# A routed-expert kernel on eight cores: gathering the first expert tile by other products, and moving one weight load behind the eighth store

## The chip, the cores and the metric

The kernel runs on all 8 cores of one Trainium2 chip. Each core computes one sample of the batch with its own copy of the weights; the cores share nothing but the memory. The metric is the device time of the slowest core in microseconds. Cores 0 to 3 lie on one die (die 0), cores 4 to 7 on the other (die 1).

## The reference

Two layers of a diffusion backbone over 2048 latent tokens and 256 context tokens, `D_MODEL` = 1024. Each layer is a mixer (latent attention, convolution, 2-D Fourier mixing, one output projection, gated residual) and a channel mixer; layer 0's is a dense SwiGLU, layer 1's is routed:

```python
def _moe_swiglu(h, router_w, wg, wu, wd):     # top-2-of-8 experts, D_FF = 2816
    t = h.reshape(b * s, d)
    logits = (t @ router_w).astype(jnp.float32)
    top_v, top_i = lax.top_k(logits, TOP_K)
    w = jax.nn.softmax(top_v, axis=-1)
    gates = jnp.einsum('nk,nke->ne', w, jax.nn.one_hot(top_i, N_EXPERTS, dtype=jnp.float32)).astype(h.dtype)
    out = jnp.zeros_like(t)
    for e in range(N_EXPERTS):
        out = out + gates[:, e:e + 1] * _swiglu(t, wg[e], wu[e], wd[e])
```

The change touches only the passage from layer 1's output projection through the router to the first expert tile.

## The kernel before, in words

**The router passage.** After attention of layer 1, TensorE runs the output projection in 4 blocks of 512 tokens (8 groups of 4 products each, `out_group`), and from the second block on one router step `router(st)` behind each group; 8 more follow alone. There are 32 steps, two for each tile of 128 tokens: four transposes by `identf` (line 907) into one of three PSUM banks, and eight small products for the logits. ScalarE copies the bank to half of `xrow[tt % 3]`, three f32 buffers of 128x1024. When both halves of a tile are there, the SP queue stores the buffer to `out` (line 2292), VectorE scales it (`norm_out`), and GpSimd adds the shift and writes `hrow[:, tt]` in bf16. The copy of tile tt waits for the store of tile tt-3 (`S["ox0..2"]`), and step st on TensorE waits for the copy of step st-3.

**The DMA queues.** All of the SP queue's transfers run in order on one hardware queue (q1 in the profile); GpSimd's run on q0. In this passage q0 still carries the casts of expert weights (`cast`, line 2034: f32 in memory to bf16 in memory), 144 transfers that are spread over the whole kernel. On SP stand, in this order: the table `iota`; `preload(0)`, the first chunk of the first expert's weights (3 MB into `wb[0]`); the 16 stores, with `preload(1)` ahead of the 13th; then `preload(2)` to `preload(5)`; then `load_h(0)` and `load_h(1)`.

**Dispatch.** VectorE works out the two experts of each token and their slots. GpSimd then scatters the rows of `hrow` to a list in memory, `hs`, with 32 indirect DMAs (line 2178). `load_h(t)` reads tile t of the list, 128 rows, into `hld`, and waits for all scatters. From `hld` TensorE makes the transposed tile `hTt` (`prep_h`), 8 products against the identity.

**The first tile.** Tile 0 doesn't wait for the list: its 128 rows are picked out of `hrow`, which is in SBUF. `oh0[:, t, :]` is a one-hot matrix, 128 tokens by 128 slots. For each of 8 slices of 128 channels 16 products accumulate `hrow` slice (as weights) against `oh0` (as moving operand, 128 columns), which gives the tile transposed, 128 products in all. ScalarE copies them to `hTt[0]`. `bcast("m")` (16 small products, paced by VectorE) follows on TensorE.

**The experts.** 39 tiles of 6 chunks each: gate and up products, SiLU on ScalarE, a product on VectorE, and down products one chunk behind. `prep_h(t+1)` stands near the end of tile t on TensorE.

Of the kernel before, what the change touches and what calls it, by code (L numbers as in the profile page):

```python
# [7 lines left out]
BF16 = mybir.dt.bfloat16  # L8
# [7 lines left out]
D = 1024  # L16
# [347 lines left out]
def pe_program(K):  # L364
    nc, S, ps = K.nc, K.S, K.ps
    pe = Eng(nc.tensor)
    cb, identf = K.cb, K.identf

    def mm(o, w, x, start, stop):
        return nc.tensor.matmul(o, lhsT=w, rhs=x, start=start, stop=stop)  # L370
# [4 lines left out]
    identb = cb[:, 0:128]  # L375
# [97 lines left out]
    for n in range(8):  # L473
        pe.wait_ge(S["xin%d" % (n % 4)], n)
        for half in range(2):
            if n >= 3:
                pe.wait_ge(S["xact"] if half else S["xdve"], n - 3)
            for q in range(4):
                dc = half * 4 + q
# [15 lines left out]
    for l in range(2):  # L495
# [14 lines left out]
        for u in (1, 0, 2, 3, 4, 5, 6, 7, 8, 9, 10, 11):  # L510
            c0, M = PCOLS[u]
            for dc in range(8):
                x = mm(ps[0:M, 6, 4 * u:4 * u + 4], w_in[:, dc, c0:c0 + M], K.shb[:, dc, :], u == 1 and dc == 0, u == 11 and dc == 7)
# [129 lines left out]
        for kc in range(2):  # L643
            x = mm(ps[0:1, 5, kc * 128:(kc + 1) * 128], K.uT[:, kc, SEQ // 2:SEQ // 2 + 1], cb[:, 352:480], True, True)
        x.then_inc(*S["pe_step"].tick("a1p", l))
        ntc = 8 if last else 10
        for tc in range(ntc):
# [3 lines left out]
            for kc in range(2):  # L651
                o = ps[:, bk, kc * 256:(kc + 1) * 256]
                if tc < 8:
                    s0 = tc % 4 * 256 + tc // 4
                    mm(o, K.uT[:, kc, s0:s0 + 255:2], ccsc, True, False)
                    x = mm(o, K.uTr[:, kc, s0:s0 + 255:2], ccns, False, True)
                else:
                    x = mm(o, K.uT[:, kc, SEQ + (tc - 8) * 128:SEQ + (tc - 7) * 128], ccsc, True, True)
# [5 lines left out]
        for g in range(CG):  # L664
# [7 lines left out]
            for dd in range(CD):  # L672
                x = mm(ps[:, g % 5, 0:nw], K.wt[:, g, dd, :], K.xp[:, g, dd:dd + nw], dd == 0, dd == CD - 1)
# [7 lines left out]
            if g == 7:  # L681
                pe.wait_ge(S["act_step"], "a1k", l)
                for c in range(2):
# [3 lines left out]
                    for sc in range(4):  # L687
                        x = mm(ps[:, 5, 2 + c:3 + c], AB[:, 4 + sc, c * 256 + 128:c * 256 + 256], altcol, sc == 0, sc == 3)
# [10 lines left out]
        for sb in range(2):  # L699
            for c in range(2):  # L700
# [5 lines left out]
                for sc in range(8):  # L706
                    x = mm(ps[:, FB[sb * 2 + c][1], :], AB[:, half(sb, sc), c * 256 + 128:c * 256 + 256], K.dft[0][:, sc, :], sc == 0, sc == 7)
# [8 lines left out]
        if not last:  # L716
            pe.wait_ge(S["d256"], 0)
            for c in range(2):
# [5 lines left out]
                for sc in range(2):  # L724
                    mm(ps[:, bk, 0:256], AB[:, 8 + sc, c * 256:c * 256 + 128], K.d256[:, sc, 0:256], sc == 0, False)
                    x = mm(ps[:, bk, 0:256], AB[:, 8 + sc, c * 256 + 128:c * 256 + 256], K.d256[:, sc, 256:512], False, sc == 1)
# [22 lines left out]
        units, at, tail = att_plan(l)  # L749
# [5 lines left out]
        for t in range(len(its) + 2):  # L755
            if last and t == 7 * per:
# [4 lines left out]
                for dc in range(8):  # L761
                    x = mm(ps[:, 7, 0:NE], K.rc[:, 128:256], K.rws[:, dc, :], dc == 0, dc == 7)
                x.then_inc(*S["pe_step"].tick("csp", 0))
            if t < len(its):
# [10 lines left out]
                for i in range(max(1, nq // 512)):  # L775
                    x = mm(ps[:, 2 + 2 * (t % 2) + i, 0:w], K.kp[pp][:, h % 2, j * 128:(j + 1) * 128],
                           K.qp[pp][:, h % 2, q0 + i * 512:q0 + i * 512 + w], True, True)
# [6 lines left out]
                if last and 0 <= c < 16:  # L784

                    name, half, q = "gs"[c // 8], c % 8 // 4, c % 4
# [6 lines left out]
            for u in sums.get(t, ()):  # L793
# [3 lines left out]
                for i in range(max(1, nq // 512)):  # L797
# [3 lines left out]
                    for q in range(nt):  # L801
                        x = mm(ps[:, i, q * 65:(q + 1) * 65], K.pt[slot[u]][:, (4 * i + q) * 128:(4 * i + q + 1) * 128], K.va[pp][:, j, h % 2, :],
                               ki == 0 and q == 0, ki == nk - 1 and q == nt - 1)
# [31 lines left out]
        for jb, (c0, ncg) in enumerate(FGRP):  # L835
            wg, wu, wd = K.wrv(jb, ncg)
            pe.wait_ge(S["wr%d" % (jb % 2)], jb, 1)
            for bi in range(6):
                if bi < 5:
                    (src, tb0, t0s, n, j) = blocks(0)[bi]  # L840
                    h0 = tb0 + t0s
                    for i in range(ncg):
# [5 lines left out]
                        for dc in range(8):  # L848
                            if jb == 0 and i == 0:
                                pe.wait_ge(S["hb"], 0, "f", bi, dc)  # L850
                            x = mm(ps[:, bg, 0:n], wg[:, dc, i * 128:(i + 1) * 128], K.hT[:, dc, h0:h0 + n], dc == 0, dc == 7)
# [4 lines left out]
                        for dc in range(8):  # L856
                            x = mm(ps[:, bu, 0:n], wu[:, dc, i * 128:(i + 1) * 128], K.hT[:, dc, h0:h0 + n], dc == 0, dc == 7)
# [83 lines left out]
    pe.wait_ge(S["hr"], 14)  # L941
    pe.wait_ge(S["dve_step"], "oh0", 0)
    for half in range(2):
        for q in range(4):
            dc = half * 4 + q
            for t_ in range(16):
                x = mm(ps[:, 4 + half, q * 128:(q + 1) * 128], K.hrow[:, t_, dc * 128:(dc + 1) * 128], K.oh0[:, t_, :], t_ == 0, t_ == 15)
        x.then_inc(*S["pe_step"].tick("hp", 0, half))
    bcast("m", lambda half: pe.wait_ge(S["dve_step"], "lg", 0) if half else None)

# [58 lines left out]
def act_program(K):  # L1009
    nc, S, ps = K.nc, K.S, K.ps  # L1010
    ac = Eng(nc.scalar)
# [373 lines left out]
    def prep_h(t):  # L1385
        for half in range(2):
            ac.wait_ge(S["pe_step"], "hp", t, half)
            if t >= 2:
                ac.wait_ge(S["mu"], (t - 2) * NCH + NCH - 1)
            copy(K.hTt[t % 2][:, half * 4:half * 4 + 4, :],  # L1390
                 ps[:, 4 + 2 * (t % 2) + half, :].rearrange("p (q t) -> p q t", q=4)).then_inc(*S["hT"].tick(t, half))

    prep_h(0)
    for half in range(2):
        bcast("m", K.mbc, half)
# [814 lines left out]
def sp_program(K):  # L2210
# [65 lines left out]
    def preload(c):  # L2276
        if c < 5:
            d(out=K.wb[c][:, 0:12288], in_=K.wsc_d[c * 128:(c + 1) * 128, :]).then_inc(*S["wp%d" % c].tick(by=16))
        else:
            d(out=K.wb[c][:, 0:6144], in_=K.wsl_d[0:128, :]).then_inc(*S["wp%d" % c].tick(by=16))  # L2280
# [2 lines left out]
    sp.wait_ge(S["pv"], 1, len(att_iters(1)) - 1)  # L2283
    sp.wait_ge(S["up"], 1, att_plan(1)[2][0] - 1)
    d(out=K.iota[:, :], in_=K.iota_d).then_inc(*S["rconst"].tick(1, by=16))
    preload(0)
    for tt_ in range(16):
        if tt_ == 12:
            sp.wait_ge(S["opa"], 1, 31)
            preload(1)  # L2290
        sp.wait_ge(S["xr"], 2 * tt_ + 1)
        d(out=K.out_d[tt_ * 128:(tt_ + 1) * 128, :], in_=K.xrow[tt_ % 3][:, :]).then_inc(*S["ox%d" % (tt_ % 3)].tick(tt_, by=16))
# [43 lines left out]
def setup(nc, known):  # L2336
# [24 lines left out]
    def at(off, name, shape, dt):  # L2361
        assert off + int(np.prod(shape[1:])) * ES[dt] <= 212832, name
        return nc.alloc_sbuf_tensor_at(name, list(shape), dt, offset=SB_LO + off)
# [161 lines left out]
    def routing(name, shape, dt=F32):  # L2525
        nonlocal o
        nb = (int(np.prod(shape[1:])) * ES[dt] + 31) // 32 * 32
        if o < F + 118528 and o + nb > F + 116992:
# [16 lines left out]
    K.wb = [at(a, "wb%d_s" % c, [128, 12288 if c < 5 else 6144], BF16)  # L2545
            for c, a in enumerate((F + 87296, F + 45568, 0, 24576, 49152, F + 33280))]
    K.oh0 = at(F + 82432, "oh0", [128, 16, TS], BF16)
    K.aT = [at(F + 74240 + 2048 * i, "aT%d" % i, [128, 4, TS], BF16) for i in range(2)]
    K.sg = [at(F + 82432 + 2048 * i, "sg%d" % i, [128, 4 * TS], F32) for i in range(2)]
    K.hld = [at(77248 + 2080 * i, "hld%d_s" % i, [128, NS, HROW], BF16) for i in range(2)]  # L2550
# [46 lines left out]
```

## Time and profile before

| what | value |
|---|---|
| device time, median of 3 runs | 3249.78 us |
| lowest and highest of the 3 | 3207.69 and 3368.91 us |
| the profiled execution's own device time | 3224.83 us |
| its span (core 0, the slowest) | 3223.6 us |
| spans of the eight cores | 3166.7 to 3223.6 us |
| TensorE matmul busy on core 0 | 2817.3 us, 87% |
| VectorE, ScalarE, GpSimd busy | 39%, 39%, 15% |
| bytes moved by DMA on core 0 | 418.12 MB, mean 130 GB/s |

The profiled execution is one run with its own time; 1.2 us of it lie outside the span. A share of busy time is an average over the whole kernel; the passage that the change touches lies between 1809 and 2025 us of the span on core 0. Times in rows are microseconds from the first instruction of the core.

### The profile page before, as it was taken

What the parts mean: (1) busy time and instruction counts of PE and PEld (TensorE: products, weight loads), DVE (VectorE), ACT (ScalarE), POOL (GpSimd) and SP (SyncE); (2) the same over time, 40 slices, a digit from 0 to 9 for tenths busy, and PEclk for the clock granted to TensorE, in tenths of its full rate; (3) what the DMA queues carried; (4) which work ended last, traced back from release to release, by engine and by line L of the source; (5) the groups of instructions that cost most, each with busy time, mean ns of one, the idle gap of its engine ahead of it and who ended that gap; (6) DMA issues with size and microseconds to landing.
All of it is one profiled execution on the core that took longest, in us unless ns stands there. A gap on an engine that the chain in (4) does not pass through costs nothing.

```text
span 3223.6 us, 72885 instructions; the slowest of 8 cores (3166.7 to 3223.6 us)
## 1 busy us (share of the span) xinstructions
PE 2817.3 (87%) x29031; PEld 1934.7 (60%) x29389; DVE 1244.7 (39%) x2490; ACT 1245.2 (39%) x1782; POOL 484.6 (15%) x540
## 2 busy tenths in 40 slices
PE   4887888889999998868888674999999998999998
PEld 2454555444455553435555464878778887787787
DVE  1568655156334446667552241212222221221122
ACT  2556889973111114557999540111111111111111
POOL 0001000010000000010000034222222222222221
PEclk8999989999999999989999966999999999999999
DMA  9878999999899879979999976162671456715311
GB/s 204 135 128 98 114 111 110 115 121 129 129 148 156 123 115 114 110 117 116 111 110 110 140 197 220 31 239 42 229 243 25 116 174 220 239 30 169 97 32 21
DMA packets 139210, 418.12 MB, mean 130 GB/s; under 512 B 46400, under 2 KB 83008, under 8 KB 115136
## 3 DMA queue, kind: packets, MB, share of 16 engines
q0 software_dynamic: 96272, 343.86, 65.8%
q1 hardware_dynamic: 39152, 67.90, 6.9%
q8 instruction: 240, 3.93, 0.5%
q10 hardware_dynamic: 3456, 1.68, 0.2%
q14 instruction: 90, 0.74, 0.1%
HBM read 1090.05 MB, written 187.20 MB: 396 GB/s over the span
## 4 chain that ended last, share of the span: by engine, by line
PE 62%; ACT 13%; DMA 10%; issue 8%; DVE 5%; SPq 0%; ACTq 0%; another core or an unknown queue 0%; DVEq 0%; POOL 0%; POOLq 0%
PE psall L370 61%; ACT pt L1015 10%; DMA wb_s<-wsc,wix 5%; DMA out<-xrow 2%; DMA xin<-x 1%; DVE xT L1423 1%; DMA wb_s<-wsl,wil 1%; DMA xp<-yd 1%; DMA mixd<-og 1%; ACT L1015 0%; ACT og L1015 0%; SPq L2243 0%; PE psall L907 0%; ACTq L201 0%
## 5 line engine op out<-in xcount | busy, mean ns | idle before, releaser
L370 PE MATMUL psall<-hTt,wb_s 128*128 128x128 bf16 x13728 | 822.9, 221 | 46.1 <-DMA wb_s<-wsc,wix 44.9
L370 PEld LDWEIGHTS psall<-hTt,wb_s 128*128 128x128 bf16 x13728 | 801.6, 99 | 96.7 <-issue 55.6
L1015 ACT ACTIVATE pt<-psall,rk 128x1024 bf16<-128x1024 f32 (+1 forms) x592 | 602.0, 1096 | 49.4 <-PE psall L370 47.1
L1415 DVE TENSOR_TENSOR aT<-sg,psall 128x512 bf16<-128x512 f32 x234 | 150.5, 643 | 910.2 <-PE psall L370 906.7
L1015 ACT ACTIVATE sg<-psall 128x512 f32<-128x512 f32 x234 | 131.4, 562 | 921.6 <-PE psall L370 912.1
L370 PE MATMUL psall<-qp,kp 96*128 96x512 bf16 x1168 | 355.2, 384 | 83.4 <-ACT pt L1015 73.0
L370 PE MATMUL psall<-wb_s,aT 128*128 128x512 bf16 x1484 | 364.5, 379 | 12.2
L2188 POOL DMA_INDIRECT wb_s<-wsc,wix x190 | 190.1, 1000 | 765.1 <-PE psall L370 717.8
L370 PEld LDWEIGHTS psall<-va,pt 128*128 128x128 bf16 x4640 | 211.8, 99 | 111.7 <-issue 29.6
L1423 DVE SCALAR_TENSOR_TENSOR xT<-psall,mod,xT 128x512 f32<-128x512 f32 x320 | 234.7, 748 | 51.9 <-PE psall L370 35.8
L370 PE MATMUL psall<-va,pt 128*128 128x65 bf16 x4640 | 235.4, 195 | 20.5 <-issue 18.2
L370 PEld LDWEIGHTS psall<-wb_s,aT 128*128 128x128 bf16 x1716 | 158.1, 98 | 147.5
L1015 ACT ACTIVATE sgt<-psall 128x512 f32<-128x512 f32 (+1 forms) x110 | 60.8, 552 | 416.2 <-PE psall L370 416.2
L370 PE MATMUL psall<-hb,w_in 128*128 128x512 bf16 (+3 forms) x866 | 195.4, 375 | 1.6 <-issue 0.6
L1415 DVE TENSOR_TENSOR aTf<-sgt,psall 128x512 bf16<-128x512 f32 (+1 forms) x110 | 69.8, 635 | 270.4 <-PE psall L370 243.5
L370 PEld LDWEIGHTS psall<-qp,kp 96*128 96x128 bf16 x1168 | 77.1, 97 | 124.7 <-issue 119.5
L370 PEld LDWEIGHTS psall<-hb,w_in 128*128 128x128 bf16 (+1 forms) x888 | 89.5, 103 | 88.3 <-issue 9.8
L2034 POOL DMA_DIRECT2D wsc<-moe_w x120 | 64.8, 547 | 510.8 <-PE psall L370 468.3
L1018 ACT ACTIVATE hTt<-psall 128x512 bf16<-128x512 f32 x78 | 42.5, 595 | 176.6 <-PE psall L370 156.8
L370 PE MATMUL psall<-hT,wr0g_s 128*128 128x512 bf16 (+1 forms) x465 | 101.9, 357 | 2.2 <-DVE aTf L1415 1.0
L370 PE MATMUL psall<-hT,wr0u_s 128*128 128x512 bf16 (+1 forms) x477 | 102.8, 358 | 0.1
L370 PE MATMUL psall<-aTf,wr0d_s 128*128 128x512 bf16 (+1 forms) x472 | 95.4, 357 | 3.0 <-DVE xT L1423 2.2
(285 smaller groups left out, 3008.7 us busy)
## 6 DMA issues: line engine op xcount, KB each, us to landing
wsc<-moe_w POOLq DMA_DIRECT2D x120, 1024.0 KB, 44.9
wb_s<-wsc SPq DMA_DIRECT2D x5, 3072.0 KB, 13.6
wsl<-moe_wl POOLq DMA_DIRECT2D x24, 512.0 KB, 42.9
adab<-ada_w POOLq DMA_DIRECT2D x8, 1536.0 KB, 14.8
hs<-zt SPq DMA_DIRECT2D x13, 780.0 KB, 20.8
hld_s<-hs SPq DMA_DIRECT2D x39, 260.0 KB
adab<-ada_w POOLq DMA_DIRECT2D x8, 1024.0 KB, 11.1
out<-xrow SPq DMA_DIRECT2D x16, 512.0 KB, 8.0
```

Of the source, the lines that this page charges most:

```text
L370: return nc.tensor.matmul(o, lhsT=w, rhs=x, start=start, stop=stop)
L1015: return nc.scalar.activation(out=o, in_=x, func=f, scale=scale, bias=bias)
L1018: return nc.scalar.activation(out=o, in_=x, func=AF.Copy, scale=scale)
L1415: return v.tensor_tensor(out=o, in0=a, in1=b, op=op)
L1423: return v.scalar_tensor_tensor(out=o, in0=a, scalar=s1, in1=b, op0=op0, op1=op1)
L2034: p.dma_start(out=dst[r0:r0 + 128, i * w:(i + 1) * w], in_=src[r0:r0 + 128, i * w:(i + 1) * w]).then_inc(*S["cast%d" % (e > 0)].tick(q, i, ...
L2188: p.indirect_dma_start(K.wb[c][:, 0:12288], None, K.wsc_d[:, :], IOA(ap=K.wix[:, t, c:c + 1], axis=0), bounds_check=lim, oob_is_err=False) ...
```

## The change

The tile's rows are now picked the other way round: the one-hots are the weights and `hrow` is the moving operand, 512 columns at a time, 16 products for each half, 32 in all. This gives the tile untransposed in PSUM. ScalarE copies each half to a new bf16 tile `row0` in SBUF, and 8 products against the identity transpose it into the same PSUM banks, from which the copy to `hTt[0]` goes on as before. `preload(0)` moves from its place ahead of the first store to a place behind the eighth. Everything else stands as it was.

```diff
@@ pe_program
     pe.wait_ge(S["hr"], 14)
     pe.wait_ge(S["dve_step"], "oh0", 0)
     for half in range(2):
+        for t_ in range(16):
+            x = mm(ps[:, 4 + half, :], K.oh0[:, t_, :], K.hrow[:, t_, half * 512:(half + 1) * 512], t_ == 0, t_ == 15)
+        x.then_inc(*S["pe_step"].tick("r0", half))
+    for half in range(2):
+        pe.wait_ge(S["act_step"], "r0c", half)
         for q in range(4):
             dc = half * 4 + q
-            for t_ in range(16):
-                x = mm(ps[:, 4 + half, q * 128:(q + 1) * 128], K.hrow[:, t_, dc * 128:(dc + 1) * 128], K.oh0[:, t_, :], t_ == 0, t_ == 15)
+            x = mm(ps[:, 4 + half, q * 128:(q + 1) * 128], K.row0[:, dc * 128:(dc + 1) * 128], identb, True, True)
         x.then_inc(*S["pe_step"].tick("hp", 0, half))
@@ act_program
+    for half in range(2):
+        ac.wait_ge(S["pe_step"], "r0", half)
+        copy(K.row0[:, half * 512:(half + 1) * 512], ps[:, 4 + half, :]).then_inc(*S["act_step"].tick("r0c", half))
     prep_h(0)
@@ sp_program
     d(out=K.iota[:, :], in_=K.iota_d).then_inc(*S["rconst"].tick(1, by=16))
-    preload(0)
     for tt_ in range(16):
+        if tt_ == 8:
+            preload(0)
         if tt_ == 12:
             sp.wait_ge(S["opa"], 1, 31)
             preload(1)
@@ setup
     K.oh0 = at(F + 82432, "oh0", [128, 16, TS], BF16)
+    K.row0 = at(81408, "row0", [128, D], BF16)
```

## Rows read from the trace of the kernel before

**Rows 1.** The list of cores: span and mean granted TensorE clock.

```profile
die 0 (median of its cores): 3204.3 us, clock 0.959
die 1 (median of its cores): 3170.5 us, clock 0.961
```

**Rows 2.** Timeline of SP's queue, core 0: start, us to the last, line, transfer, count.

```profile
1809.49 0.53 SPq L2278 DMA_DIRECT2D wb_s<-wsc  x1
1821.26 85.30 SPq L2292 DMA_DIRECT2D out<-xrow  x12
1906.64 0.38 SPq L2278 DMA_DIRECT2D wb_s<-wsc  x1
...
1984.12 0.80 SPq L2310 DMA_DIRECT2D hld_s<-hs  x2
```

**Rows 3.** Timeline of ScalarE, core 0; in brackets the idle time before and its releaser.

```profile
1857.05 1.09 ACT L1018 ACTIVATE xrow<-psall 128x512 f32<-128x512 f32 x2 [25.50 <-DMA out<-xrow]
...
1868.21 1.09 ACT L1018 ACTIVATE xrow<-psall 128x512 f32<-128x512 f32 x2 [8.15 <-DMA out<-xrow]
...
1922.18 1.08 ACT L1018 ACTIVATE xrow<-psall 128x512 f32<-128x512 f32 x2 [4.63 <-DMA out<-xrow]
```

**Rows 4.** DMA queues, 1827 to 1844 us: packets, MB, share of 16 engines.

```profile
q1 hardware_dynamic: 115, 2.80, 60.0%
q0 software_dynamic: 124, 0.88, 36.9%
```

**Rows 5.** The same view, 1845 to 1867 us.

```profile
q0 software_dynamic: 324, 1.92, 86.3%
q1 hardware_dynamic: 324, 1.19, 14.2%
```

**Rows 6.** The chain of waits in order of time, core 0: start, us, what.

```profile
1873.27 0.85 PE psall L907 x4
1874.12 3.23 PE psall L370 x12
```

**Rows 7.** Busy time by stretch, core 0: engines with instructions, TensorE clock, DMA share, GB/s.

```profile
1880.00:1890.00 10.00, 9.77 (x38) 7.20 (x38) 3.00 (x4) 4.21 (x10) 3.63 (x2) 0.50 0.30 122
1890.00:1900.00 10.00, 9.95 (x76) 8.15 (x76) 6.03 (x8) 6.04 (x13) 4.73 (x2) 0.96 0.27 107
1900.00:1910.00 10.00, 9.93 (x83) 8.78 (x83) 5.74 (x6) 7.14 (x15) 5.04 (x3) 1.00 0.48 139
```

**Rows 8.** Timeline of TensorE, core 0: first tile's products to tile 1.

```profile
1941.17 7.19 PE L370 MATMUL psall<-oh,hrow 128*128 128x128 bf16 x89 [8.69 <-DVE oh L1415]
...
1981.17 0.27 PE L370 MATMUL psall<-oh,hrow 128*128 128x128 bf16 x1 [2.53 <-issue]
...
1988.17 5.09 PE L370 MATMUL psall<-dgs,rc 128*128 128x128 f32 x16
1993.05 9.03 PE L370 MATMUL psall<-hTt,wb_s 128*128 128x128 bf16 x128
...
2023.06 0.61 PE L370 MATMUL psall<-cb,hld_s 128*128 128x128 bf16 x8
```

**Rows 9.** Timeline of core 4 for the same work.

```profile
1937.89 9.36 PE L370 MATMUL psall<-oh,hrow 128*128 128x128 bf16 x128 [8.68 <-DVE oh L1415]
...
1977.22 1.89 PE L370 MATMUL psall<-wb_s,aT 128*128 128x512 bf16 x8
...
1982.83 7.58 SPq L2310 DMA_DIRECT2D hld_s<-hs  x4
...
1986.44 1.01 PE L370 MATMUL psall<-cb,hld_s 128*128 128x128 bf16 x8 [7.34 <-DMA hld_s<-hs]
```

**Rows 10.** The scatters, core 0: duration min, median, max in ns, first and last start.

```profile
L2178 POOL DMA_INDIRECT hs<-hrow,sl x32: 967/972/2684, 1939.3 to 1980.5; - x32
```

**Rows 11.** Timeline of core 2: last product of the first tile, and the copy behind it.

```profile
1959.94 0.27 PE L370 MATMUL psall<-oh,hrow 128*128 128x128 bf16 x1 [1.16 <-issue]
...
1977.01 0.60 ACT L1018 ACTIVATE hTt<-psall 128x512 bf16<-128x512 f32 x1 [34.77 <-remote]
```

## The prediction

> **What bounds the kernel now.** I began with the list of cores [rows 1]. Core 0, of die 0, sets the time, and die 0's cores take 34 us longer than die 1's at nearly the same clock, so the difference should be seen as a wait somewhere in their traces. The chain of waits puts 62% of the span on TensorE; in the touched passage it runs through two other things, and both belong to the change.
>
> The first is the ring of three `xrow` buffers. SP issues the chunk's load at 1809.5 us and the first twelve stores between 1821.3 and 1906.6 us [rows 2]. ScalarE's copy of tile 3 waits 25.5 us for the first store to land and tile 4's 8.2 us [rows 3]. TensorE stands idle meanwhile, and behind it works at a granted clock of 0.50 (1.2 of 2.4 GHz): from 1880 to 1890 us it is busy without a break, with 38 instructions, against 83 at 1.00 twenty us later [rows 7]. So the stall is paid twice: once idle, once slow.
>
> The second is the first tile. On core 0, 89 of its 128 products go in 7.2 us; the rest trickle, one about every 2.8 us at the end, until 1987 us, and the 16 products of the broadcast and then the gate products follow only then, at 1988.2 and 1993.05 us [rows 8]. On core 4 all 128 go in 9.4 us, tile 0 ends at 1979.1 us and tile 1 waits 7.3 us for its rows [rows 9]. Tile 1 starts at 2023.1 us on core 0 and 1986.4 us on core 4: 36.7 us, which is about what separates the dies. The trickle lasts as long as the scatters, which GpSimd issues one after another from 1939.3 to 1980.5 us [rows 10], and ends with them: SP sees the last one landed at 1984.1 us [rows 2]. On core 2 the copy behind the last product came 17 us after it, once the scatters were over [rows 11]. So on die 0 TensorE's signals seem to get out slowly in that stretch. I know no cause, and treat it as a rate.
>
> **The load behind the eighth store.** From 1827 to 1844 us the load moved 2.80 MB beside the casts [rows 4], so its 3.15 MB (128 x 12288 in bf16) take 3.15/2.80 x 17 = 19 us, and no store moves until then. With it gone the first store begins 19 us earlier, and tile 3's copy comes at 1857.1 - 19 = 1838 us. It doesn't come unstalled (the wait began at 1857.1 - 25.5 = 1831.6 us), as the casts stay: from 1845 to 1867 us the two queues moved 324 packets each [rows 5], turn about, so each store waits for as many cast packets as it has itself. By that the stores land 11.2 us apart (1857.1 to 1868.2) [rows 3], and tile 4 is copied at about 1849, tile 5 at about 1859.
>
> The casts also end earlier. Beside the load they had 124 packets in 17 us, 7.3 per us [rows 4]; beside stores 324 in 22 us, 14.7 per us [rows 5]. In 19 us that is 140 packets more, 9.5 us of their later work. So from about 1865 us the stores have the engines to themselves and no longer hold anyone.
>
> TensorE then runs unbroken from about 1860 us with router step 13, which before stood at 1877.4 us: step 12's transposes began at 1873.3 and a step takes 0.85 + 3.23 = 4.1 us at the low clock [rows 6]. That is 17 us ahead. The low level lasted 22 us of unbroken work before (from step 11 at 1869 us, a step ahead of rows 6, to 1891 us, as the stretch from 1890 us has 0.96 [rows 7]); given the same, it ends at about 1881 us, at step 18. Before, step 18 came at about 1894.5 us. From there both go at the same pace, so the twelfth store is 14 us earlier. Bounds: nothing gained if the stores are held as long by something else; at most 85.3 - 11 x 4.2 = 39 us if no store ever held a copy (two steps of 2.1 us for a tile at the full clock, half of rows 6). I take 14, near the casts' rows, for those are measured next to stores.
>
> The load itself is now issued behind store 7, at about 1875 us, and store 8 and all later ones stand behind it, `preload(1)` too. What it costs alone is shown by `preload(1)`: issued at 1906.6 us, store 12 behind it, whose landing released the copy of tile 15 at 1922.2 us after a wait of 4.6 us [rows 2, 3]. So load and store take some 13 us from the store's issue. Tile 11's copy wants store 8 about 13 us after tile 8's at the full clock, later at the low one: 0 to 4 us of wait, taken as 0, as it falls in the stretch at low clock. The DMA engines have room: share 0.30 from 1880 to 1890 us [rows 7]. The chunk is first read at 1993 us, over 80 us after it lands.
>
> The Trainium skill says the opposite of this edit ("DMA: Bandwidth & Descriptors", Rules for kernel authors): issue a DMA early, compute, wait late. By that rule the old place is right and the move gains nothing, which is the third rival below; the trace speaks against it, as the early issue costs what stands in the queue behind it.
>
> The passage behind the router (the slots on VectorE, 32 scatters of 1.28 us each) has a fixed length and shifts as a whole: 14 us.
>
> **The first tile's products.** Removed: 128 weight loads and 128 products of 128 columns; in their place 32 with 512 columns, two copies of 128x512 on ScalarE (0.6 us each, as the `hTt` copy [rows 11]), 8 products with the identity (0.61 us [rows 8], 1.01 us at the lower clock [rows 9]). The moving columns are the same 16384. A product of 512 columns has its pace in the row of 8 in 1.89 us, 0.24 us each [rows 9], so 32 take 7.6 us, and some 10 us with the low clock at the start; with a copy, the transposes and a copy behind it about 12.5 us, against 9.4 + 0.6 us. Where TensorE isn't held back (die 1) that costs 2.5 us, hidden under tile 1's wait of 7.3 us [rows 9]; without this cover it would cost 2.5 us. The two new waits of TensorE hold the broadcast's products and tile 0 behind them; on ScalarE nothing else is due.
>
> The skill's page "TensorE: Matmul & The Clock Gate" (Back-to-back issue gap) gives 131 ns for a sustained product of 512 columns; the 32 would take 4.2 us and the first tile would break even on die 1. The row above disagrees, with 0.24 us.
>
> On core 0 the count of instructions matters, not the columns: 40 products with 40 weight loads instead of 128 with 128. The trickle let 39 products and their loads through in 39 us, most of them early. Of the new 40 and the 16 of the broadcast some 20 are done before it sets in, and the other 36 fit into it. Tile 0's gate products then start when the scatters are over instead of 8.9 us later (1984.1 to 1993.05) [rows 2, 8]; with signals and copy 7 us gained. Bounds: if the row copy's signal comes out only at the end, the copy, transposes and copy (2.5 us) come on top of the broadcast's 4.9 us, 1988.2 to 1993.05 [rows 8]: 3 us lost. If core 0 behaves as core 4, tile 1 starts 3.6 us behind SP's issue of its rows [rows 9], 1987.7 instead of 2023.1 us: 35 us gained. I take 7, as it supposes the row's rate.
>
> **Sum**, against the profiled execution's 3224.83 us: 14 + 7 = 21 us, 3204 us. Core 0 stays the slowest. The median of the three runs lies 25 us above that execution and the lowest 17 us below; I keep to the execution, and widen for that.
>
> **The rivals.**
> - **The trickle goes away** with the short instruction list. For it: it never occurs on die 1. Against: it follows the scatters, which stay. 3224.8 - 14 - 35 = 3176 us.
> - **TensorE's signals are held to the end**, and two more round trips with ScalarE are the wrong thing to add; for it core 2's 17 us [rows 11]. 3224.8 - 14 + 3 = 3214 us.
> - **The load isn't what held the stores.** The casts take every turn anyway, and the stall moves to tile 4 and 5; only the first tile's 7 us and 2 of the router are left: 3216 us. Against: 60% of the engines' time went to the load [rows 4].
> - **Slower: the load meets the casts again.** If the casts are still queued when store 7 is issued, the load takes 19 us again, stores 8 to 10 wait behind it, tile 11 stalls some 10 us and the clock drops to 0.50 for another 24 us, 12 us lost. With the 14 us gained: 8 us later than before, and with nothing from the first tile 3233 us. It decides when casts remain 8 us or more after store 7's issue.
>
> **How the numbers follow.** Forecast 0.50, trickle gone 0.15, signals held 0.13, load innocent 0.10, slower 0.12. The forecast alone spans 3190 to 3216 (the first term 8 to 22, the second 1 to 13). The range takes in 3176 and 3233 and some of the difference between the runs: 3165 to 3245 us. Two per cent is 65 us, about what a measurement here can tell from none: only the first rival, together with such a difference, gets there. Faster by over 2% 0.07, within 0.89, slower 0.04.
>
> **What would show it.** The first wait of a copy for `out<-xrow` falls from 25.5 to some 7 us; twelve stores in some 71 us instead of 85.3; store 7 issued with no casts left; tile 11's copy without a wait; gate products on core 0 within 2 us of SP's `hld` issue; tile 1 about 21 us earlier than 2023.1. Wrong would be: a wait at tile 11 over 5 us, a trickle that outlasts the scatters, or a tile 1 that waits for `hld` on die 0.

## The result, and the profile after

| | before | after |
|---|---|---|
| median of 7 executions | 3297.66 us | 3190.04 us |
| lowest | 3200.95 us | 3183.04 us |
| profiled execution | 3224.83 us | 3187.47 us |

The ratio after/before is 0.994, 95% interval 0.9919 to 0.9961: some 19 us (12 to 26) less on a level of 3200 us. It is not the ratio of the two medians: some executions of both kernels take 50 to 280 us longer than the others (in the two of the changed kernel one die's cores had a granted clock of 0.83 instead of 0.96), and the comparison leaves those out. Two later measurements gave 0.9929 and 0.9954 (below), so the gain is there in all three, and it is well under 2%.

The list of cores of the changed kernel, as in [rows 1]:

```profile
die 0 (median of its cores): 3159.3 us, clock 0.963
die 1 (median of its cores): 3180.6 us, clock 0.963
```

Before, die 0 was the longer one by 34 us; now die 1 is, by 21 us. First the router on core 0, SP's queue, the answer to [rows 2]:

```profile
1817.25 53.79 SPq L2300 DMA_DIRECT2D out<-xrow  x8
1871.09 0.42 SPq L2285 DMA_DIRECT2D wb_s<-wsc  x1
1875.86 12.99 SPq L2300 DMA_DIRECT2D out<-xrow  x4
1888.94 0.38 SPq L2285 DMA_DIRECT2D wb_s<-wsc  x1
...
1970.12 7.79 SPq L2318 DMA_DIRECT2D hld_s<-hs  x4
```

ScalarE's copies into `xrow` on core 0, three of the six that waited for a store, against [rows 3]:

```profile
1835.56 1.08 ACT L1022 ACTIVATE xrow<-psall 128x512 f32<-128x512 f32 x2 [8.01 <-DMA out<-xrow]
...
1847.67 1.08 ACT L1022 ACTIVATE xrow<-psall 128x512 f32<-128x512 f32 x2 [9.11 <-DMA out<-xrow]
...
1905.20 1.08 ACT L1022 ACTIVATE xrow<-psall 128x512 f32<-128x512 f32 x2 [5.38 <-DMA out<-xrow]
```

The DMA queues from 1871 to 1890 us, while the load moves, against [rows 4, 5]:

```profile
DMA packets 831, 5.68 MB, mean 299 GB/s; under 512 B 89, under 2 KB 89, under 8 KB 700
...
q1 hardware_dynamic: 828, 5.65, 83.2%
```

And the busy time by stretch, against [rows 7]:

```profile
1860.00:1870.00 10.00, 9.77 (x43) 7.95 (x43) 4.64 (x5) 4.64 (x11) 3.26 (x2) 0.50 1.03 201
1870.00:1880.00 10.00, 9.95 (x65) 7.67 (x67) 5.49 (x6) 6.31 (x14) 4.49 (x3) 0.84 0.96 314
1880.00:1890.00 10.00, 9.93 (x78) 8.22 (x80) 5.40 (x6) 7.05 (x16) 6.29 (x3) 1.00 0.69 277
```

In these rows the first wait fell from 25.5 to 8.0 us, tile 4's copy comes 12.1 us behind tile 3's, twelve stores take 1888.94 - 1817.25 = 71.7 us instead of 85.4, the software queue of the casts (q0) has no packet left when the load is issued, and the clock is at 1.00 (2.4 GHz) from 1880 us, where it was at 0.50 until 1890. The load's neighbours are now stores, not casts, and on this core none of the copies between tile 7's and tile 15's waits for one.

Now the first tile. TensorE on core 0, against [rows 8], and the scatters, against [rows 10]:

```profile
1924.56 8.46 PE L370 MATMUL psall<-hrow,oh 128*128 128x512 bf16 x31 [9.06 <-DVE oh L1422]
...
1937.66 7.31 PE L370 MATMUL psall<-hTt,wb_s 128*128 128x128 bf16 x128
...
1973.82 1.01 PE L370 MATMUL psall<-cb,hld_s 128*128 128x128 bf16 x8 [7.70 <-DMA hld_s<-hs]
```
```profile
L2185 POOL DMA_INDIRECT hs<-hrow,sl x32: 967/971/2683, 1922.3 to 1963.5; - x32
```

Core 0 isn't held back any more: it behaves as core 4 did in [rows 9]. Now it is the cores of the other die whose engines get through slowly while the scatters run; "the held die" below always means the die where the trace shows this. TensorE on core 7, which is the slowest:

```profile
1922.88 9.84 PE L370 MATMUL psall<-hrow,oh 128*128 128x512 bf16 x32 [8.69 <-DVE oh L1422]
...
1944.93 0.77 PE L370 MATMUL psall<-dgs,rc 128*128 128x128 f32 x2 [10.47 <-DVE dgs L1426]
1952.06 0.77 PE L370 MATMUL psall<-dgs,rc 128*128 128x128 f32 x2 [6.36 <-issue]
...
1969.52 0.77 PE L370 MATMUL psall<-dgs,rc 128*128 128x128 f32 x2 [5.73 <-issue]
...
1972.29 9.23 PE L370 MATMUL psall<-hTt,wb_s 128*128 128x128 bf16 x128
...
2002.50 0.61 PE L370 MATMUL psall<-cb,hld_s 128*128 128x128 bf16 x8
```

and VectorE on the same core, which makes the diagonal tiles of that broadcast:

```profile
1951.63 0.28 DVE L1426 TENSOR_SCALAR dgs<-identf,mod 128x128 f32<-128x128 f32 x1 [6.84 <-remote]
1956.76 0.42 DVE L1426 TENSOR_SCALAR dgs<-identf,mod 128x128 f32<-128x128 f32 x1 [4.85 <-remote]
```

The 32 picking products and the 8 transposes go through unhindered. Then it is the broadcast that crawls: 11 us for its first step, then 5 to 7 us from one to the next, where core 0 takes 1.0 us, until the scatters are over (SP issues the `hld` load at 1966.3 us there). The gate products start 6 us behind that, and tile 1 36 us behind it.

### The profile page after: what moved, and what is told of

Same layout as the page of the kernel before. It is cut to its first block, busy times and chain, and to the rows that moved or that the text cites. A ratio compares the mean times of both kernels' runs of the same rounds, so it can differ in the third digit from the quotient of the medians.

```text
span 3186.3 us, 73073 instructions; the slowest of 8 cores (3150.9 to 3186.3 us)
## 1 busy us (share of the span) xinstructions
PE 2823.6 (89%) x29301; PEld 1919.3 (60%) x29301; DVE 1246.8 (39%) x2490; ACT 1246.6 (39%) x1784; POOL 483.6 (15%) x540
## 4 chain that ended last, share of the span: by engine, by line
PE 62%; ACT 14%; DMA 11%; issue 7%; DVE 4%; another core or an unknown queue 1%; SPq 1%; ACTq 0%; DVEq 0%; POOL 0%; POOLq 0%
PE psall L370 62%; ACT pt L1019 11%; DMA wb_s<-wsc,wix 5%; DMA out<-xrow 2%; DMA xin<-x 1%; DVE xT L1430 1%; DMA mixd<-og 1%; DMA xp<-yd 1%; DMA adab<-ada_w 0%; ACT L1019 0%; SPq L2250 0%; ACT og L1019 0%; ACTq L201 0%; DVE qra L1422 0%
## 5 line engine op out<-in xcount | busy, mean ns | idle before, releaser
L370 PE MATMUL psall<-wb_s,aT 128*128 128x512 bf16 x1716 | 408.4, 379 | 0.0
L370 PEld LDWEIGHTS psall<-qp,kp 96*128 96x128 bf16 x1168 | 77.0, 97 | 124.1 <-issue 118.4
L370 PE MATMUL psall<-mixcf,w_out_s 128*128 128x512 bf16 (+1 forms) x288 | 72.6, 382 | 24.0 <-ACT mixcf L1022 24.0
## 6 DMA issues: line engine op xcount, KB each, us to landing
out<-xrow SPq DMA_DIRECT2D x16, 512.0 KB, 10.6
```

## The measure used below

Executions differ in when the passage starts, so I measure inside it, from the profiled execution of each kernel. **Router**: from SP's issue of `iota` to the first scatter, mean of 8 cores; it holds what moving the first chunk's load can change. **Tile 1**: from SP's issue of tile 0's `hld` load, which follows the last scatter's landing, to the first product that reads `hld_s`, mean of four cores, once for the die that is held and once for the other.

| kernel | router, us | tile 1, held die | other die |
|---|---|---|---|
| before, first profile | 123.3 | 37.8 (die 0) | 3.7 |
| before (c1) | 120.4 | 36.4 (die 1) | 3.7 |
| changed, first profile | 113.9 | 34.7 (die 1) | 3.8 |
| changed (c2) | 111.4 | 31.7 (die 1) | 3.7 |
| changed (c3) | 114.0 | 30.3 (die 1) | 3.8 |
| load only (e1) | 112.6 | 42.0 (die 1) | 3.9 |
| products only (e2) | 120.4 | 30.7 (die 1) | 3.8 |
| no last casts (e3) | 92.9 | 34.2 (die 1) | 3.7 |
| half the scatters (e4) | 116.6 | 21.3 (die 1) | 10.2 |
| load behind store 3 (e5) | 124.1 | 29.4 (die 1) | 3.8 |
| second load later (e7) | 110.5 | 26.7 (die 1) | 3.9 |
| broadcast in the tile (e8) | 116.3 | 32.8 (die 1) | 3.9 |
| broadcast in the tile and second load later (e9) | 110.5 | 29.6 (die 1) | 4.0 |
| no early tile (e6) | 116.6 | the first tile itself waits for `hld` | |

The scatters themselves, first issue to `hld`, take 44.6 to 47.3 us on either die in all of them but e4 (34), e7 and e9 (49 to 51). In these three the `hld` load is issued earlier or later behind the first scatter than elsewhere, so their values for tile 1 are not to be set beside the others'.

## The experiments

**The two kernels again, side by side.** Unchanged code, a second and a third time.

> The kernel before once more, on the chip that the next three runs use. In the profile of before the slow products of the first tile stood on die 0's cores, in the profile of after the same passage is slow on die 1's. Theory A, the program decides the die: here again die 0 has the long spans, by some 30 us, and its tile 1 starts about 35 us later than on die 1. Theory B, the chip or the execution decides it: the dies may swap, and the ratio to itself is 1.000 within 0.003.

> The changed kernel on the same chip. Both theories: ratio 0.994 to before, twelve stores in 70 us, tile 1 about 14 us earlier on the undisturbed die. Theory A: die 1 has the long spans by some 20 us. Theory B: whichever die is long in the run of before here is long in this one too.

> The changed kernel as it is, beside the two variants of it below and the kernel before. Both theories: ratio 0.993 (0.989 to 0.997) against the kernel before, as in the two measurements of it so far; on one die the gate products of tile 0 start only 30 to 50 us after its 32 picking products, behind the eight products of the broadcast, each of which waits 5 to 6 us for its partner on VectorE.

The kernel before, compared with itself, gives 0.998 (0.9936 to 1.0023); the changed one gives 0.9929 (0.9899 to 0.9959) and 0.9954 (0.9934 to 0.9973). In this profile of the kernel before it is die 1 that is held, die 0 not. TensorE on its core 5:

```profile
1932.86 7.56 PE L370 MATMUL psall<-oh,hrow 128*128 128x128 bf16 x83 [8.69 <-DVE oh L1415]
...
1973.48 0.27 PE L370 MATMUL psall<-oh,hrow 128*128 128x128 bf16 x1 [2.65 <-issue]
...
1985.33 7.31 PE L370 MATMUL psall<-hTt,wb_s 128*128 128x128 bf16 x128
...
2013.62 0.61 PE L370 MATMUL psall<-cb,hld_s 128*128 128x128 bf16 x8
```

It is the picture of [rows 8], on the other die, with the same program. So the program doesn't decide which die is held. Of the thirteen profiles that have the early tile, the first is the only one with die 0 held. Whether the chip or the execution decides it is not shown: the later profiles are from two chips and have die 1 held on both, and the chip of the first isn't known.

The list of cores doesn't tell which die is held. In the profile of c2 the trace shows die 1 held (tile 1 31.7 us behind `hld`, 3.7 us on die 0), and yet die 0 is the longer one, at the lower clock:

```profile
die 0 (median of its cores): 3182.6 us, clock 0.952
die 1 (median of its cores): 3169.4 us, clock 0.962
```

In the 51 executions of the kernel before that entered the three later comparisons, die 1 was the longer one in 47; in the other four die 0's clock (median of its cores) was 0.93 to 0.945 against 0.96. Three of those four are the only ones of the 51 that took longer than the first profile's 3224.83 us.

**Each part alone.** e1 is the kernel before with the load moved, e2 the changed kernel with the load back at its old place:

```diff
+    preload(0)
     for tt_ in range(16):
-        if tt_ == 8:
-            preload(0)
```

> Only the load moves behind the eighth store; the first tile keeps its 128 products. Theory A, the load carries the gain: twelve stores take 70 us instead of 76 to 85, everything behind shifts by 10 to 14 us on every core, ratio 0.995 to 0.997. Theory B, the products carry half of it on the core that sets the time: ratio 0.998, with the slow products still spread over the time of the scatters on one die.

> Only the first tile's products change; the load stays ahead of the stores. Theory A, the products are hidden or lose as much as they give: ratio 0.999 to 1.001, the first copy still waits 25 us for its store. Theory B, they give 7 us or more on the slow die: ratio 0.998 or less. If the slow passage goes away with the short list of instructions (the first rival), some 35 us on the slow die and a ratio of 0.990.

Products only: 0.9979 (0.994 to 1.0019), not told from no change by the time. Load only: two executions that can be compared, 3200.3 and 3181.2 us, beside a median of 3198 us for the kernel before; too few for an interval. The passage says more. The load's place decides the router: 112.6 us with the load moved and 120.4 us without, whichever products follow. The products decide the held die's tile 1: 30.7 us behind `hld` with the 32, 42.0 us with the 128, and 3.8 and 3.9 us on the other die.

**Are the casts what is left?** The changed kernel, with the casts of the last two chunks left out (their rows are written with zeros long before, so that part of the last expert's weights is zero). The diff shows the main line; the zero writes and the waits that go with them are left out.

```diff
-            if q >= NE * NCH:
+            if q >= NE * NCH - 2:
                 return
```

> The changed kernel without the last six casts (the last two chunks of the last expert, which are zeros here, so their share of the output is left out). Theory A, with the load gone the stores are held by the casts' turns in the DMA engines: the waits of tiles 3 to 7 fall from 3 to 9 us each to under 2 us, and twelve stores take 47 to 52 us instead of 66 to 72. Theory B, a store is slow by itself beside the copies of the other cores: still over 62 us.

One execution: 3180.0 us, beside a median of 3210 us for the kernel before. SP's queue on core 0, and ScalarE's last waiting copy there:

```profile
1830.23 29.86 SPq L2306 DMA_DIRECT2D out<-xrow  x8
```
```profile
1893.15 1.08 ACT L1022 ACTIVATE xrow<-psall 128x512 f32<-128x512 f32 x2 [4.82 <-DMA out<-xrow]
```

Eight stores in 29.9 us instead of 53.8, no wait left at tiles 3 to 7 on any core, and the router at 92.9 us, 18 to 21 less than the changed kernel's. The casts' traffic is what still holds the stores. The time doesn't show all of it: the passage began later in this kernel, `iota` at 1818.1 us on the mean of its cores instead of 1805.1 to 1812.3 in the three profiles of the changed kernel, and the gap opens long before, between the issue of the `xp` transfers (1370.3 us on core 4, 1367.0 in c2) and that of the `dft` load which waits for them (1393.2 and 1382.0). Whether the zero writes at 1180 us do that isn't settled. So only the passage can be read here.

**The load behind the fourth store.**

```diff
-        if tt_ == 8:
+        if tt_ == 4:
             preload(0)
```

> The load stands behind the fourth store instead of the eighth, where the casts still run. Theory A, the load costs little only where the casts are over: it takes 14 us or more, the copy of tile 7 waits 10 us or more, twelve stores take 75 us or more, ratio to before 0.997 to 1.000. Theory B, any place behind the first stores does, since the engines' work is the same: twelve stores in 66 to 72 us, ratio 0.993 to 0.995.

0.9975 (0.9955 to 0.9994) against the kernel before, where the changed kernel has 0.9929 to 0.9954. SP's queue and the stalled copy on core 0:

```profile
1843.13 0.66 SPq L2285 DMA_DIRECT2D wb_s<-wsc  x1
1853.98 53.90 SPq L2300 DMA_DIRECT2D out<-xrow  x8
```
```profile
1884.22 1.09 ACT L1022 ACTIVATE xrow<-psall 128x512 f32<-128x512 f32 x2 [13.22 <-DMA out<-xrow]
```

Issued while casts are still queued, the load holds store 4, and tile 7's copy waits 10.6 to 13.9 us on the eight cores. The router takes 124.1 us, as if the load hadn't been moved at all.

**Is it the scatters that hold TensorE?** The changed kernel with the second of each tile's two scatters left out (each token's second expert gets no row).

```diff
     for tt_ in range(16):
-        for k in range(2):
+        for k in range(1):
...
-    sp.wait_ge(S["scat"], 15, 1)
+    sp.wait_ge(S["scat"], 15, 0)
```

> The changed kernel with 16 of the 32 scatters: the rows of each token's second expert are left out, the work behind is the same. Theory A, engine signals are slow on one die for as long as the scatters run: SP issues the list's loads 18 to 22 us earlier, and on that die tile 1 still starts 30 us or more behind them, so it comes some 20 us earlier too. Theory B, it is the weight loads on SP's queue that slow them: the slow stretch ends where it did, and tile 1 on that die moves by under 5 us.

One execution: 3168.2 us. TensorE on core 5 (die 1), then the same core's scatters and SP's loads of the list:

```profile
1952.17 0.77 PE L370 MATMUL psall<-dgs,rc 128*128 128x128 f32 x2 [2.87 <-DVE dgs L1426]
1953.66 2.08 PE L370 MATMUL psall<-dgs,rc 128*128 128x128 f32 x6 [0.72 <-DVE dgs L1426]
1955.53 8.63 PE L370 MATMUL psall<-hTt,wb_s 128*128 128x128 bf16 x128
...
1985.14 0.61 PE L370 MATMUL psall<-cb,hld_s 128*128 128x128 bf16 x8
```
```profile
L2185 POOL DMA_INDIRECT hs<-hrow,sl x16: 967/971/2685, 1928.3 to 1948.6; - x16
...
1962.00 27.46 SPq L2318 DMA_DIRECT2D hld_s<-hs  x4
```

The crawl begins at the same place, goes at 3.6 us a step (4.5 for the first) instead of 5 to 7 and ends at 1953 us, 23 us behind the first picking product instead of 49 as on core 7 above. Held and free die now differ by 5 us in their spans (3162.1 and 3157.3), not by 21. The crawl goes with the scatters.

More exactly, it goes with their issue on GpSimd and not with their landing. With half of them the last is issued 20 to 21 us behind the first, the rows have landed only after 34 us, and the last gap of over 1 us on TensorE ends after 22 to 25 us on the four cores of the held die. With all of them the last is issued after 40 to 42 us, and in the five profiles of the two kernels that last gap ends after 46 to 51 us. e7 below moves the landing alone, to 50 us, and the last gap still ends after 47 to 50 us.

**No early tile.** Tile 0's rows come from `hs` as those of all other tiles do; the picking products and the `row0` copies are gone, the broadcast stays.

```diff
-            x = mm(ps[:, 4 + half, :], K.oh0[:, t_, :], K.hrow[:, t_, half * 512:(half + 1) * 512], t_ == 0, t_ == 15)
...
+    pe.wait_ge(S["hld0"], 0)
...
-            x = mm(ps[:, 4 + half, q * 128:(q + 1) * 128], K.row0[:, dc * 128:(dc + 1) * 128], identb, True, True)
+            x = mm(ps[:, 4 + half, q * 128:(q + 1) * 128], K.hld[0][:, 0, dc * 128:(dc + 1) * 128], identb, True, True)
```

> The first tile isn't picked out of SBUF at all: it comes from the list as all others, behind the scatters. Theory A, on the slow die the early tile gives little: there tile 1 starts some 34 us behind SP's issue of the list's loads, as in the changed kernel (32 to 37 us), and only the other die loses 25 to 30 us; ratio to before 0.995 to 1.000. Theory B, the early tile is worth its 30 us to the core that sets the time: ratio 1.003 or more.

Two comparable executions, 3212.3 and 3212.7 us, beside 3203.5 to 3214.4 us of the kernel before. TensorE on core 4 (die 1):

```profile
1968.24 1.01 PE L370 MATMUL psall<-cb,hld_s 128*128 128x128 bf16 x8 [41.49 <-DMA hld_s<-hs]
1970.27 4.92 PE L370 MATMUL psall<-hTt,wb_s 128*128 128x128 bf16 x51 [1.01 <-ACT hTt L1017]
```

On every core tile 0's gate products now start 5 us behind `hld`. Tile 1 then stands 35 us behind it (34.7 to 35.9). That costs die 0 its advantage (median span 3198.4 us, against 3176.9 in the kernel before beside it), and die 0 now sets the time. Die 1 loses nothing (3186.9 against 3199.8, of which the load's move gives some). Compared with these 35 us, the early tile gives a held die some 4 us when it is picked by 32 products (31.4 us in the mean of the profiles below) and costs it some 4 us when it is picked by 128 (38.7 us). On a free die it gives some 31 us. So the early tile is worth little on the held die, which sets the time otherwise.

**The broadcast out of the way.** The changed kernel with the eight broadcast steps, their diagonal tiles and their copies behind the fourth chunk of tile 0 (e8). e9, at the end, has the second load's move as well. Left out of the diff are the same moves on ScalarE and VectorE.

```diff
-    bcast("m", lambda half: pe.wait_ge(S["dve_step"], "lg", 0) if half else None)
...
             x.then_inc(*S["md"].tick(t, c))
+        if jn == 3:
+            bcast("m", None)
```

> The eight products of the broadcast of the gate row m, with their diagonal tiles on VectorE and their two copies on ScalarE, are moved from between the picking and the first tile's gate products to the middle of the first tile (behind its fourth chunk). Nothing else changes. Theory A (on the die where signals are slow during the scatters the eight round trips of 5 to 6 us hold the first tile): the gate products start within 13 us of the first picking product on all cores, where they took 30 to 50 us on one die; tile 1 then waits for its rows on most cores and starts 8 to 12 us behind their load's issue instead of 30 to 36, 15 to 25 us sooner on that die. The time falls by 8 to 15 us more than the change does: ratio 0.989 (0.985 to 0.991). Theory B (TensorE itself starts its products late while the scatters run, whatever they wait for): the gate products start early but come one by one with microseconds between them until the scatters are over, tile 1 starts 28 us or more behind the load's issue on that die as now, ratio 0.993 to 0.994.

0.9967 (0.9946 to 0.9988): theory A's 0.985 to 0.991 is excluded, and theory B's 0.993 to 0.994 lies just below the interval; the changed kernel beside it (c3) has 0.9954. TensorE on core 7:

```profile
1938.18 3.64 PE L370 MATMUL psall<-hTt,wb_s 128*128 128x128 bf16 x36 [3.10 <-ACT hTt L1022]
1942.35 0.22 PE L370 MATMUL psall<-hTt,wb_s 128*128 128x128 bf16 x1 [0.53 <-issue]
...
1959.83 0.27 PE L370 MATMUL psall<-hTt,wb_s 128*128 128x128 bf16 x1 [2.65 <-issue]
...
1971.50 6.73 PE L370 MATMUL psall<-hTt,wb_s 128*128 128x128 bf16 x78 [0.48 <-issue]
...
2002.81 0.61 PE L370 MATMUL psall<-cb,hld_s 128*128 128x128 bf16 x8
```

The gate products start 34 us earlier than on core 7 above, 36 of them go at once, then they come one by one, most 1.5 to 3.6 us apart, although the profile shows nothing that they wait for: weights and `hTt` have long been there. When the scatters are over most of tile 0 is still to do, and tile 1 starts 31.8 us behind `hld` (1971.0). In the changed kernel the broadcast crawls through this time in the gate products' stead.

**The second load later**, behind the thirteenth store.

```diff
-        if tt_ == 12:
+        if tt_ == 13:
             sp.wait_ge(S["opa"], 1, 31)
             preload(1)
```

> The second chunk's load stands behind the thirteenth store instead of the twelfth. It lands while the scatters run and is first needed about 40 us later, so nothing waits for it. Theory A (a load delays the copies queued behind it by the time that its packets take turns with the stores'): the wait of tile 15's copy (4.8 to 6 us in the changed kernel) goes down to under 2 us, the router's last steps come 3 to 5 us sooner, and with them the scatters and tile 1 on every core: ratio against the kernel before 0.992 where the changed kernel has 0.993 to 0.994. Theory B (behind the scatters' start the end is set by DMA traffic, and whatever of the load is put off is paid there): tile 15's wait goes, but tile 1 starts when it did, ratio 0.994.

The ratio is 0.994 (0.9919 to 0.996). SP's queue on core 0, and the last of ScalarE's copies there that waits for a store:

```profile
1876.93 17.88 SPq L2300 DMA_DIRECT2D out<-xrow  x5
1894.90 0.39 SPq L2285 DMA_DIRECT2D wb_s<-wsc  x1
1897.48 8.59 SPq L2300 DMA_DIRECT2D out<-xrow  x3
```
```profile
1890.32 1.08 ACT L1022 ACTIVATE xrow<-psall 128x512 f32<-128x512 f32 x2 [3.55 <-DMA out<-xrow]
```

Tile 15's wait is gone on all eight cores and the router is 1 to 3.5 us shorter (110.5 us, against 111.4 to 114.0). But from the first scatter to `hld` it now takes 49.9 us instead of 46: the load moves beside the scatters and lengthens them. On the held die tile 1 doesn't come later for it, 76.8 us behind the first scatter (75.8, 77.4 and 80.2 in the changed kernel's three profiles), as it is the crawl that sets it there. What the router gained is no more than one profile differs from the next. The ratio is what theory B forecast; theory A's 0.992 lies just inside the interval, so the time alone doesn't exclude it.

> Both moves in one kernel. Theory A: the two gains add up, ratio 0.987 (0.983 to 0.991). Theory B: as the changed kernel, 0.993 to 0.994.

0.9935 (0.991 to 0.9959), router 110.5, scatters 49.8 us: as e7, and as theory B has it. No version beats the changed kernel by more than the measurement can tell.

## Why the prediction was right and where it was wrong

**What held** is the direction, and that it would stay under 2%. **The time** forecast was 3204 us, the median is 3190; of the median shown, 3249.78 us, the forecast makes -1.4%, the measured ratio is -0.6%.

**The step that failed is the sum, by the core and the execution it was made on.** It takes 21 us off 3224.83 us, because core 0 of that execution was the slowest. Its router took 130.1 us, the second longest of the sixteen cores in the two profiles of the kernel before; their means are 123.3 and 120.4. Core 0 set beside core 0 seems to confirm the term (130.1 and 117.2 us, 12.9 less), but in c1 core 0 takes 115.1 us with the load at its old place: one core can't carry the comparison. Carried from core 0 to the other cores the first term shrinks, and carried from that execution to the others the level does: the executions that entered the later comparisons had medians of 3198 to 3210 us. "I keep to the execution" was the choice that cost it; that the lowest of the three lay 17 us below it stood in the text and was used for the range alone.

**Term 1, the load: 14 us forecast, about 7 measured.** Its sub-steps held on the core for which they were made. First wait 7 us forecast, 8.0 found; tile 3's copy 1838 and 1835.6; tile 4's 11.2 us behind it, and 12.1; tile 5's at 1859 and 1858.6; full clock from 1881, and from 1880 at the latest (the stretch from 1870 already has 0.84); twelve stores in 71 us, and 71.7; no casts at store 7, and none; tile 11 without a wait, and none (up to 3.3 us on other cores of the same profile, up to 5.9 us in the variants). But core 0 started from 85.4 us and the average core from 78.5 and 75.4. By the router's means, seven profiles with the load behind store 7 and the casts in place (113.9, 111.4, 114.0, 112.6, 116.6, 116.6 of e6, 116.3) stand at 114.5 us and three with the old place (123.3, 120.4, 120.4) at 121.4: 6.9 us. The bounds of 0 and 39 us hold it; the value was taken from the wrong core. That the casts set the rest was right, and e3 shows the size: 18 to 21 us.

**Term 2, the first tile: 7 us forecast, 7 measured, by another road.** On the held die tile 1 stands 38.7 us behind `hld` with the 128 products (37.8, 36.4, 42.0) and 31.4 us with the 32 (34.7, 31.7, 30.3, 30.7, 29.4; e3, with 34.2 us, is left out for its missing casts): 7.4 us. The reason given was that the number of instructions that must pass during the scatters counts, and this survives: the 32 pass before the crawl begins. Two details fell, in opposite directions, so that the size comes out at 7 us is partly luck. I let the broadcast's products pass as instructions among others, some every 2.8 us; they crawl, at 5 to 7 us a step on core 7, as each step wants an answer from VectorE. And "the gate products start when the scatters are over" is only roughly so: from 23 us before `hld` (c2, core 4) to 7 us behind it. It matters little, as e8 shows, since those that start early crawl too. On the free die the 12.5 us for the whole were 13.1 on core 0, up to the first gate product (1924.56 to 1937.66), and hidden as forecast: tile 1 waits for its rows by 4.3 to 7.7 us in the changed kernel's three profiles.

**"Core 0 stays the slowest"** was wrong, and with it the check that tile 1 on core 0 would come 21 us earlier. It came 49 us earlier (2023.1 to 1973.8), and it waited for `hld`, which the prediction had named as a sign of being wrong. Of the 49 us, 35 are that die 0 wasn't the held die in this execution; the first rival (the trickle goes away with the shorter list) would read the same profile as its proof. The four cores of die 1 in the same profile, and c1, where the kernel before is held on die 1, refute it.

**The rivals.** Load innocent: refuted by the router's 7 us. Signals held to the end: refuted, the row copies' signals come through in 0.6 us on the held core 7 too, before the crawl begins. The slower one didn't occur, but its mechanism exists: e5 shows it four stores earlier, where it takes back the whole gain of the load's move (124.1 us against 121.4 at the old place).

The rule of the Trainium skill against this edit ("DMA: Bandwidth & Descriptors", Rules for kernel authors: issue a DMA early) would have left the load at the front. Here the late issue is the better one by 7 us of router. The Trainium skill's rate in "TensorE: Matmul & The Clock Gate" (Back-to-back issue gap), 131 ns for a sustained product of 512 columns, would make an estimated 4.2 us of the 32 products; the profile has 8.5 us on core 0 for 31 of them and 9.8 us on core 7, so the row's 0.24 us was the better price.

**What stays open.** Terms of 7 and 7 us make 14 us; the three ratios say 15 to 23. The rest lies within their intervals and within what one execution differs from the next in the passage (2 to 3 us in the mean of 8 cores); no run separates it. Why one die's engines get through slowly while GpSimd issues the scatters, and what chooses the die, no run here shows.

## What to carry to other kernels

Before costing an edit on the slowest core of one profile, look at the same passage on all cores: if the core is an outlier in that passage, the edit's gain there isn't the kernel's gain, and the execution's own level isn't the level that will be measured. A transfer in an in-order queue costs what stands behind it: put it where its companions in the engines have run out and its first reader is still far. Work brought forward into a stretch in which the engine is held back isn't done earlier unless it fits in before the stretch begins.

## What the runs showed of the hardware

- While the 32 indirect scatters are issued, TensorE, ScalarE and VectorE of one die get through slowly, those of the other don't: TensorE's independent products come up to 3.6 us apart (0.06 us in the unhindered stretch: 128 in 7.3), and a round trip between TensorE and VectorE takes 5 to 7 us, once 11, on core 7 of the changed kernel, 2.4 to 4.6 us on its core 4, and 1.0 on the free core 0. The two dies run the same program, and GpSimd issues the 32 scatters in 40 to 42 us on both.
- It doesn't set in with the first scatter: in the two profiles of the kernel before, 79 to 89 products of the first tile go at full pace, and the first gap of over 1 us on TensorE ends 10 to 18 us behind the core's first scatter.
- Its end goes with the issue and not with the landing: 5 to 11 us behind the last issue with 32 scatters (both kernels), 1 to 5 us behind it with 16, where the rows have landed only 9 to 12 us later still. With half the scatters the round trip is 3.6 us on core 5.
- Moving a 3 MB load beside the scatters lengthened them from 46 to 50 us, and the slow stretch not at all.
